# Six weight rooms instead of four, own x on another queue, and a last load in two pieces

**Profile.** How to read it: one execution, slowest core, us unless ns; L and a number is a source line. 1 busy time by engine, 2 the same in 40 slices (tenths; PEclk the granted TensorE clock), 3 DMA queues, 4 the chain that set the end, 5 groups by cost and what they waited for, 6 DMA issues and landing times.

```text
span 946.0 us, 12683 instructions; the slowest of 8 cores (940.6 to 946.0 us)
## 1 busy us (share of the span) xinstructions
PE 842.5 (89%) x3758; PEld 634.6 (67%) x3758; DVE 724.5 (77%) x850; ACT 604.3 (64%) x770; POOL 86.3 (9%) x93
## 2 busy tenths in 40 slices
PE   4999999999999999999888899998989778777884
PEld 3888778888878888887856565656566445444552
DVE  3847987876776645577598999999988777777895
ACT  5734675635556543575477888898976666666783
POOL 0000233300000033003300000000000000000033
PEclk9999999999999999999799999999999999999997
DMA  8771434444453544499989999999999999999980
GB/s 267 245 226 50 174 114 153 135 134 136 137 173 103 164 135 134 141 317 327 325 303 343 342 339 338 337 345 339 331 341 342 330 339 344 341 331 344 342 303 25
DMA packets 33395, 236.31 MB, mean 250 GB/s; under 512 B 3728, under 2 KB 3984, under 8 KB 5040
## 3 DMA queue, kind: packets, MB, share of 16 engines
q1 hardware_dynamic: 33184, 234.98, 74.5%
q0 software_dynamic: 144, 0.52, 0.2%
HBM read 234.96 MB, written 0.52 MB: 249 GB/s over the span
## 4 chain that ended last, share of the span: by engine, by line
PE 52%; DMA 22%; DVE 10%; issue 9%; ACT 6%; SPq 0%; DVEq 0%; ACTq 0%; POOL 0%; POOLq 0%
DMA raw<-in_w_down 16%; PE ps L1498 7%; PE ps L1500 7%; PE ps L1499 7%; DVE lo L920 7%; ACT w_hi L560 4%; DMA raw<-in_w_pg 3%; PE ps L1671 3%; PE ps L1493 3%; PE ps L1495 3%; PE ps L1494 3%; PE ps L1672 2%; PE ps L1703 2%; PE ps L1484 2%; PE ps L1587 2%
## 5 line engine op out<-in xcount | busy, mean ns | idle before, releaser
L920 DVE TENSOR_TENSOR lo<-raw,w_hi 128x1024 fp32r<-128x1024 f32 x436 | 525.7, 1242 | 134.9 <-ACT w_hi L560 133.9
L560 ACT ACTIVATE w_hi<-raw 128x1024 fp32r<-128x1024 f32 x438 | 447.1, 1052 | 132.3 <-DMA raw<-in_w_down 47.8
L1703 PE MATMUL ps<-w_hi,a_stat 128*128 128x512 f32 x256 | 111.4, 435 | 41.4 <-DVE lo L920 41.1
L1498 PE MATMUL ps<-u,w_hi 128*128 128x512 f32 x320 | 128.5, 402 | 15.4 <-DVE lo L920 15.3
L1500 PE MATMUL ps<-u,lo 128*128 128x512 f32 x320 | 126.0, 394 | 0.0
L1499 PE MATMUL ps<-u,w_hi 128*128 128x512 f32 x320 | 126.0, 394 | 0.0
L1671 PE MATMUL ps<-w_hi,x_stat 128*128 128x512 f32 x256 | 110.7, 432 | 14.0 <-DVE lo L920 12.1
L1703 PEld LDWEIGHTS ps<-w_hi,a_stat 128*128 128x128 f32 x256 | 49.1, 192 | 89.4 <-issue 82.9
L1704 PE MATMUL ps<-lo,a_stat 128*128 128x512 f32 x256 | 102.4, 400 | 0.0
L1672 PE MATMUL ps<-lo,x_stat 128*128 128x512 f32 x256 | 102.3, 400 | 0.0
L1671 PEld LDWEIGHTS ps<-w_hi,x_stat 128*128 128x128 f32 x256 | 49.2, 192 | 58.6 <-issue 51.7
(11 more groups left out here) (212 smaller groups left out, 1013.1 us busy)
## 6 DMA issues: line engine op xcount, KB each, us to landing
raw<-in_w_up SPq DMA_DIRECT2D x64, 1024.0 KB, 15.5
raw<-in_w_down SPq DMA_DIRECT2D x64, 1024.0 KB, 32.0
raw<-in_w_in SPq DMA_DIRECT2D x55, 1024.0 KB, 5.3
raw<-in_w_out SPq DMA_DIRECT2D x16, 1024.0 KB, 11.3
raw<-in_w_pg SPq DMA_DIRECT2D x16, 1024.0 KB, 32.1
raw<-in_xT SPq DMA_DIRECT2D x3, 1024.0 KB, 11.2
raw<-in_w_pp SPq DMA_DIRECT2D x2, 1024.0 KB, 30.7
raw<-in_xT SPq DMA_DIRECT2D x2, 512.0 KB, 8.0
```

The lines of the kernel that those rows point to most:

```text
L560: act.activation(w_hi[:, hf % STAGES, :], raw_half(hf), ACT.Copy).then_inc(w_hi_ready, 1)
L920: v.tensor_tensor(lo_half(hf), raw, hi.bitcast(F32), ALU.subtract).then_inc(w_lo_ready, 1)
L1498: pe.matmul(out, hi[:, w], u[:, k, 0, :], start=first, stop=False)
L1703: pe.matmul(ps[:, bank, :], stat[:, k + i, :], hi[:, w], start=k + i == first, stop=False)
```

**Timings so far.**

| | us |
|---|---|
| time, median of 3 runs (lowest to highest) | 946.72 (944.62 to 949.51) |
| the profiled execution's own time | 947.66 |
| its span on the slowest core (all cores: 940.6 to 946.0) | 946.0 |
| TensorE matmul busy (share of the span) | 842.5 (89%) |
| VectorE busy | 724.5 (77%) |
| ScalarE busy | 604.3 (64%) |
| GpSimd busy | 86.3 (9%) |
| share of the chain that ended last: PE, DMA, DVE, issue, ACT | 52%, 22%, 10%, 9%, 6% |
| read from HBM | 234.96 MB |

**Task.**

```python
u = rmsnorm(h, g_mix); z = u @ w_in            # 2048 -> 7184
y_h = head_rmsnorm(recurrence(HGRN2: q, f, i)) * silu(g)      # 8 heads, key = value dim 128
y_g = head_rmsnorm(recurrence(GLA: conv+silu of q, k, v; alpha)) * silu(r)   # 4 heads, 128 / 256
h = h + concat(y_h, y_g) @ w_out               # 2048 -> 2048
h = h + square(relu(rmsnorm(h, g_mlp) @ w_up)) @ w_down       # 2048 -> 8192 -> 2048
h = h + sigmoid(rmsnorm(h, g_ple) @ w_pg) * (p @ w_pp)        # 2048 -> 2048, 256 -> 2048
out = rmsnorm(h, g_final)
```

**Modification.** The ring has six rooms, and the order in which rooms are taken from `w_out` on is written anew for six. The space that the program sets aside for descriptors of dynamic DMAs is set to 256. Own x has no tile of its own any more, but lies over `kl`, and ScalarE's queue loads it when the last scores are done. The last load is made in two pieces, and its last half is split in two pieces of 512 columns. The norm's refining step multiplies the mean by -0.5 beforehand, and then has three operations; before it called this function, of four:

```diff
--- before.py
+++ after.py
@@ -98,7 +98,8 @@
 HG_STEPS = (VALUE_STEPS, (2, 5, 8, 4, 7, 9, 11))
 HG_SPACE = (3, 2)
 FOLD_AT = {1: H_PAIR[2] + 5, 2: H_PAIR[3] + 5, 3: H_PAIR[4] + 5, 4: H_PAIR[5] + 6, 5: H_PAIR[6] + 3, 6: H_OUT + 3}
-RING = 4
+RING = 6
+SCRATCH = 256
 STAGES = 4
 PG_GROUPS = D // S
 
@@ -243,7 +244,7 @@
         zf = at("zf", 32768, [P, D])
         h = at("h", 40960, [P, KT, OWN])
         th = at("th", 45056, [P, KT, OWN])
-        x_own = at("x_own", 49152, [P, KT, OWN])
+        x_own = kl[:, :, :, :].rearrange("q a b (c t) -> q (a b c) t", t=OWN)
         sq = at("sq", 53248, [P, KT, OWN])
         pp_at = u_region + 57344
         pp = at("pp", 57344, [P, KT, OWN])
@@ -258,7 +259,7 @@
 
         small_landed, wa_landed, wa_zeroed = sem("small_landed"), sem("wa_landed"), sem("wa_zeroed")
         landed = [sem(f"landed{i}") for i in range(RING + 17)]
-        landed_late = [sem(f"landed_late{i}") for i in range(2)]
+        landed_late = [sem(f"landed_late{i}") for i in range(3)]
         x_own_landed, stored = sem("x_own_landed"), sem("stored")
 
         w_hi_ready, w_lo_ready, half_done = sem("w_hi_ready"), sem("w_lo_ready"), sem("half_done")
@@ -394,12 +395,12 @@
                 order.extendleft([ROOM_A + 1, ROOM_A])
             if n == n_out:
 
-                old = [slot_of[n_last + i] for i in range(4)]
-                order = deque([ROOM_A + 2, old[2], ROOM_A + 3, old[3], ROOM_ZF, ROOM_Z, old[0], ROOM_T[0], old[1], ROOM_H, ROOM_X, ROOM_T[1],
-                               ROOM_U_OWN, ROOM_A, ROOM_A + 1, ROOM_PP])
-            if n == n_out + 20:
+                old = [slot_of[n_last + i] for i in range(6)]
+                order = deque([old[0], old[1], ROOM_A + 2, old[2], ROOM_A + 3, old[3], ROOM_ZF, ROOM_Z, old[4], ROOM_T[0],
+                               old[5], ROOM_H, ROOM_X, ROOM_T[1], ROOM_U_OWN, ROOM_A, ROOM_A + 1, ROOM_PP])
+            if n == n_out + 22:
                 order.appendleft(ROOM_KT)
-            if n == n_out + 23:
+            if n == n_out + 25:
                 order.extendleft([ROOM_CODES, ROOM_LEVELS, ROOM_V])
             while n >= n_out:
                 if ROOM_A <= order[0] < ROOM_A + UP_GROUPS and first >= H_UP + 2 * KT * (order[0] - ROOM_A + 1) - 2:
@@ -426,6 +427,8 @@
 
         def landed_value(n, part=1):
 
+            if part and n == len(items) - 1:
+                return landed_late[2], 16
             return (landed_late[n], 16) if part and n < 2 else (landed[slot_of[n]], landed_at[n])
 
         block = ctx.enter_context(nc.Block())
@@ -470,6 +473,9 @@
                     for k, done in ((0, landed), (HALF, landed_late)):
                         sp.dma_start(first_dst[:, k:k + HALF], first_src[:, k:k + HALF]).then_inc(done[0], 16)
                         sp.dma_start(dst[:, k:k + HALF], src[:, k:k + HALF]).then_inc(done[1], 16)
+                elif n == len(items) - 1:
+                    sp.dma_start(dst[:, 0:HALF], src[:, 0:HALF]).then_inc(landed[slot], 16)
+                    sp.dma_start(dst[:, HALF:], src[:, HALF:]).then_inc(landed_late[2], 16)
                 else:
                     sp.dma_start(dst, src).then_inc(landed[slot], 16)
                 if n == 2:
@@ -542,8 +548,6 @@
                 for lv in range(LEVELS):
                     level_sub(G, lv)
                     level_products(G, lv)
-            pool.wait_ge(half_done, last_half[latest[ROOM_X]] + 1)
-            pool.dma_start(x_own[:, :, :], io["xT_own"]).then_inc(x_own_landed, 16)
             for c in range(PG_GROUPS - 1):
                 gate_add(pool, c)
                 pool.tensor_tensor(group(sq, c), group(h, c), group(h, c), ALU.mult).then_inc(g_sq, 1)
@@ -557,6 +561,11 @@
                 act.wait_ge(*landed_value(*place[hf]))
                 if hf >= STAGES:
                     act.wait_ge(half_done, hf - STAGES + 1)
+                if hf == H_ALL - 1:
+                    for i in range(2):
+                        w = slice(i * S, (i + 1) * S)
+                        act.activation(w_hi[:, hf % STAGES, w], raw_half(hf)[:, w], ACT.Copy).then_inc(w_hi_ready, 1)
+                    return
                 act.activation(w_hi[:, hf % STAGES, :], raw_half(hf), ACT.Copy).then_inc(w_hi_ready, 1)
 
             def x_hi(k):
@@ -890,6 +899,9 @@
                         act.activation(group(sq, c), group(h, c), ACT.Square).then_inc(g_sq, 1)
 
             for hf in range(H_ALL + 12):
+                if hf == H_OUT + STAGES + 4:
+                    act.wait_ge(b6_full, b6(f"scores2.{LEVELS}") + 1)
+                    act.dma_start(x_own, io["xT_own"]).then_inc(x_own_landed, 16)
                 if hf < 16:
                     for k in range(hf // 4 * 4, hf // 4 * 4 + 4):
                         if hf % 4 == (0 if k % 4 < 2 or k >= 4 else 1):
@@ -916,6 +928,13 @@
                     hi, raw = hi.rearrange(by_k, c=P), raw.rearrange(by_k, c=P)
                     v.tensor_tensor(hi[:, :, P - 2 * RANK:P - RANK], raw[:, :, P - RANK:],
                                     hi[:, :, P - RANK:].bitcast(F32), ALU.subtract).then_inc(w_lo_ready, 1)
+                    return
+                if hf == H_ALL - 1:
+                    for i in range(2):
+                        w = slice(i * S, (i + 1) * S)
+                        v.wait_ge(w_hi_ready, hf + 1 + i)
+                        v.tensor_tensor(lo_half(hf)[:, w], raw[:, w], hi[:, w].bitcast(F32), ALU.subtract)\
+                            .then_inc(w_lo_ready, 1)
                     return
                 v.tensor_tensor(lo_half(hf), raw, hi.bitcast(F32), ALU.subtract).then_inc(w_lo_ready, 1)
 
@@ -1341,10 +1360,18 @@
                     v.wait_ge(h_sum, n + 1)
                 v.tensor_scalar(norm[:, 0, 0:OWN], sums, 1.0 / D, EPS, ALU.mult, ALU.add)\
                     .then_inc(ms_dve, 1)
+                v.wait_ge(ms_dve, 5 * n + 1)
+                v.tensor_scalar(norm[:, 0, OWN:2 * OWN], norm[:, 0, 0:OWN], -0.5, None, ALU.mult).then_inc(ms_dve, 1)
 
             def rs_refine(n):
+                r, tmp, half_mean = norm[:, 1, 0:OWN], norm[:, 2, 0:OWN], norm[:, 0, OWN:2 * OWN]
                 v.wait_ge(ms_act, 2 * n + 2)
-                refine(norm[:, 1, 0:OWN], norm[:, 1, 0:OWN], norm[:, 2, 0:OWN], norm[:, 0, 0:OWN], ms_dve, 5 * n + 1)
+                v.wait_ge(ms_dve, 5 * n + 2)
+                v.tensor_tensor(tmp, r, r, ALU.mult).then_inc(ms_dve, 1)
+                v.wait_ge(ms_dve, 5 * n + 3)
+                v.tensor_tensor(tmp, tmp, half_mean, ALU.mult).then_inc(ms_dve, 1)
+                v.wait_ge(ms_dve, 5 * n + 4)
+                v.scalar_tensor_tensor(r, tmp, 1.5, r, ALU.add, ALU.mult).then_inc(ms_dve, 1)
 
             def rs_tiles(n=8):
                 return norm[:, 1, 0:OWN].unsqueeze(1).broadcast_to([P, n, OWN])
@@ -1699,6 +1726,8 @@
                 hi, lo = staged(hf)
                 pe.wait_ge(w_lo_ready, hf + 1)
                 for i in range(2):
+                    if i and hf == H_ALL - 1:
+                        pe.wait_ge(w_lo_ready, hf + 2)
                     w = slice(i * S, (i + 1) * S)
                     pe.matmul(ps[:, bank, :], stat[:, k + i, :], hi[:, w], start=k + i == first, stop=False)
                     mm = pe.matmul(ps[:, bank, :], stat[:, k + i, :], lo[:, w], start=False, stop=k + i == last)
@@ -1806,7 +1835,7 @@
 
 
 def build_program():
-    nc = bass.Bass("TRN2", target_bir_lowering=False)
+    nc = bass.Bass("TRN2", target_bir_lowering=False, dynamic_dma_scratch_size=SCRATCH)
 
     def given(name, shape):
         return nc.dram_tensor("in_" + name, shape, F32, kind="ExternalInput").ap()
```

**Effect.** New time over old: 0.9933, so faster.

| | before | after |
|---|---|---|
| time, median of 3 executions before and of 8 after (lowest to highest undisturbed) | 946.72 (944.62 to 949.51) | 941.02 (939.54 to 942.23) |
| median of the undisturbed executions alone | 947.27 | 940.84 |
| ratio of after to before, 95% interval | | 0.9933 (0.9916 to 0.9951) |
| profiled execution: its own time, span | 947.66, 946.0 | 941.16, 939.4 |
| spans of the eight cores, mean | 943.4 | 936.0 |

The ratio is a gain of 6.3 us of 946.72 (4.6 to 8.0). Executions in which one die ran at a lower clock are left out of the highest times and of all comparisons.

The account below looks back on a forecast made before the run. TensorE, then the loads were taken to bound the kernel where the change acts. Terms 6.2 + 0.7 + 0.5 + 0.25 = 7.6 us gave 939.1 us; small risks made it 939.5, range 936.5 to 943.0.

Parts of the forecast that it names:

- the lead of two loads: From 300 to 395 us two more rooms load 2.10 MB ahead; at 340 GB/s every later landing comes 6.2 us earlier.
- the lead gets past the stretch at 465 us: At 465 to 475 us rooms run out; two more move that limit by two loads, so the lead should pass.
- The step on own x: ScalarE issues own x near 465 to 475 us instead of about 494; half of 1.5 us counted, 0.7 us.
- The tail's 0.75 us: At the end: 0.5 us from landing and splitting in pieces, 0.25 us from the shorter last refine.
- landing and splitting overlap: In the tail, landing and splitting the last load in pieces lets the steps overlap, an estimated 0.5 us.
- The shorter refine: In the last refine one step less takes 0.21 us and a gap of 0.04 off the chain, 0.25 us.
- the largest term: The two loads of lead from two more rooms, 2.10 MB at 340 GB/s, 6.2 us.
- small risks: Risks such as losing the lead at the 465 us gap through ScalarE's new wait; forecast moved from 939.1 to 939.5 us.

**Why the prediction was right, and where not.**

The prediction said that the end follows the loads, that two more rooms of 1 MB put them two loads ahead, and that the end comes 939.5 us after the start, 7.2 us sooner. Measured were 941.02 us and a gain of 6.3 us (4.6 to 8.0); in a second comparison the ratio was 0.9919 (0.9904 to 0.9933).

**The main cause is the lead of two loads, and its size was near.** Forecast were 2.10 MB at 340 GB/s, 6.2 us. The changed kernel is 2.1 MB ahead at 100 us and 2.0 MB ahead at 800 us, with the same TensorE work done by then in the first part (94.86 of 95 us busy from 300 to 395 us in both). In a second profile it is 2.8 MB ahead at 800 us; a kernel with four rooms and all else as changed is 0.8 MB ahead there, so that 1.2 MB in the one profile and 2.0 MB in the other belong to the rooms alone. With six rooms, the old tail, and own x landing in time but not in idle DMA time, the kernel took 0.9940 (0.9921 to 0.9958) of the time, 5.7 us less. With the rooms put back to four and all else as changed it took 0.9982, with five rooms 0.9949, with six 0.9933 and 0.9919: 3.1 us for the fifth room, 1.5 to 2.8 us for the sixth, 4.6 to 6.0 us for both.

**That the lead gets past the stretch at 465 us was right too.** The prediction held that the rooms run out there, and that two more rooms move that limit along. With the two rooms taken away from `w_out` on, the lead was built up as before (63.7 MB at 395 us), but the DMA idled 5.82 us from 455 to 500 us where it had idled 0.88 in the changed kernel, and the ratio was 0.9968. So here the rooms had to be more in number in the later stretch in which rooms limit the loads, too.

**The step on own x missed what the move averts.** The prediction counted 0.7 us, half of 1.5 us, for moving 0.52 MB out of a full stretch of the DMA, and gave no reason for the half. The size is near what the idle time gives: as the mean of the cores the DMA idled 0.97 us from 455 to 500 us before, and 0.17 us with four rooms, the moved own x and the new tail, a kernel that was 1.7 us (0.3 to 3.1) faster. (The share of 0.69 that the prediction read is that of the slowest core, which idled 3.8 us; the others idled 0.03 to 1.67 us.) What the prediction didn't see is that VectorE waits for own x: 0.7 to 1.9 us on every core before the change, and longer with more rooms. Own x had to wait until the last load in a room that it overlapped was used, and with six rooms that load comes four halves later. With six rooms and own x by that old rule, VectorE waited 4.5 to 4.9 us for it on every core, TensorE was busy 4.66 us of 10 on the slowest one and went on at a granted clock of 0.51, rooms came free late, the DMA idled 5.35 us from 500 to 560 us, and the ratio was 0.9984, where the changed kernel beside it had 0.9919: nearly the whole gain of the rooms was gone. With own x six halves earlier and nothing else changed the wait and the idle time were gone (0.20 us), and the ratio was the 0.9940 above. Whether it is better still to load own x at 465 us, into idle DMA time, than at 487 us is not settled: three comparisons with it at 465 us gave 0.9902 (old tail), 0.9919 and 0.9933 (new tail), and only the first one's interval (up to 0.9920) stays clear of that of 0.9940 (from 0.9921). It must land before it is needed, at 499 to 505 us.

**The tail's 0.75 us was mis-sized; it is 0.05 us.** The prediction took the wait of ScalarE for the last load (0.45 us before it) for what ends the tail, and let landing and splitting overlap for 0.5 us. But VectorE is behind by then: its last splits run without a gap from 920.46 to 929.26 us in the kernel before and from 913.38 to 922.26 us in the changed one, and there the last pieces lie ready for it about 2 us before it takes them. Pieces that come sooner don't help an engine that has a queue. From the end of the last packet of weights to the end it takes 22.25 us before, 22.09 and 22.46 in two profiles of the changed kernel, and 22.17 with six rooms and the old tail (means of the cores). The shorter refine did take 0.23 to 0.26 us, from 2.84 us (2.81 with six rooms and the old refine) to 2.58 us between the sum of squares and the scaling, on all cores. But in every kernel with the new tail the last square on ScalarE comes later: from the gated addition to that sum it is 2.65 us instead of 2.38, on all cores. So from the last split to the scaling it is 12.40 us instead of 12.45. The new tail isn't what delays that square: with six rooms, the old tail and the old refine it comes as late, on all cores, in the two kernels in which ScalarE issues own x later in its program, and then it is 12.7 us from the last split to the scaling; in the one in which ScalarE issues it at 463 to 465 us the square isn't late, and it is 12.42 us. What does delay it stays open.

**The forecast of the time held because the largest term held, and in part by luck.** The tail's 0.75 us wasn't there, and the 0.4 us taken off for small risks made up for about half of it. That the rooms brought their 6 us hung on the move of own x, which the prediction counted at 0.7 us and for another reason: with own x at its old place six rooms brought only about 1.5 us.

The Trainium skill, page "SBUF — State Buffer", section "SBUF size: 192, 224, or 256?", takes 16 KiB of each partition off for the descriptors of DMAs that GpSimd's queue issues. By that figure the rooms and the queue of own x may belong to one change, as two rooms of 2048 float32 are 16 KiB a partition too. No run here shows the space; the traces show the queue alone, 144 packets on q10 after and on q0 before.

The Trainium skill, page "Trainium Kernel Development and Optimization", section "Key Constraints", says that DMAs of SyncE's, ScalarE's and GpSimd's queues run on the same 16 engines and interleave. The traces agree: beside a full or nearly full stream of weights own x took 9.8 to 11.1 us from issue to landing by GpSimd's queue and 8.7 to 10.5 us by ScalarE's, and 4.9 to 7.1 us by ScalarE's where the weights ran out of rooms at the same time.

**What to carry to other kernels.**

Where a stretch that is bound by compute is followed by one that is bound by loads, each further buffer is worth its bytes divided by the rate of the later stretch (here 3.1 us for 1 MB at 340 GB/s; measured were 1.5 to 3.1 us), provided that it is there in every stretch in between in which buffers limit the loads. Look also at what waits for a buffer to be given up: more buffers in the round move that moment, and a small load tied to it can come late and cost nearly as much as the buffers bring. Before a last load is cut in pieces, see whether the engine behind it has a gap to fill.

**What the runs showed that was not expected.**

- A wait of 4.5 to 4.9 us on VectorE came back as 5.35 us of idle DMA some 10 us later (means of the cores). On the slowest core TensorE was busy 4.66 of 10 us and then had a granted clock of 0.51 over 10 us, the lower level of 1.2 GHz for nearly all of it; on the others the clock was 0.71 to 0.89. With the wait gone, the idle time went to 0.20 us.
- A load of 0.5 MB takes 9 to 11 us from issue to landing when the stream of weights is full or nearly so, by ScalarE's queue as by GpSimd's; it has to be issued that much ahead.
- The same last square on ScalarE starts 0.27 us later in some of these kernels than in others, on every core alike, with the old tail as with the new one. In the changed kernel that took back what the operation saved on VectorE had gained, though the one doesn't come from the other.
